# Adds to h in the gate stages moved from VectorE to GpSimd, gate norm and first norm summed by TensorE, three weight loads moved into GpSimd's walk

## The diff under test

- In the gate stages VectorE only multiplies the projection by the gate; GpSimd adds the product to h, under a semaphore of its own.
- The norm "gn", and "n0" of group 0, are summed by TensorE: after each square one matmul adds that chunk into the bank (eight matmuls a norm instead of seven adds on GpSimd and one matmul).
- GpSimd issues three weight loads ahead of its walk through ORDER; the next three (both halves of w_o and the first block of w_1), with the load of p, come after it has added the squares of group 1's first norm.
- In the q, k and v projections the head norm "hb" comes one or two jobs later, and group 0 takes five PSUM banks in turn instead of three.

```diff
--- before.py
+++ after.py
@@ -47,9 +47,14 @@
 
 
 
+def by_chunk(ph, gi):
+
+    return ph == "gn" or ph == "n0" and gi == 0
+
+
 def norm_tail(st, ph, gi, lag=0):
 
-    out = [[] for _ in range(lag)] + [[("nm", st, ph, gi), ("rs", st, ph, gi)]]
+    out = [[] for _ in range(lag)] + [([] if by_chunk(ph, gi) else [("nm", st, ph, gi)]) + [("rs", st, ph, gi)]]
     if not ph.startswith("fn"):
         out += [[("ap", st, ph, gi, c), ("ap", st, ph, gi, c + 1)] for c in range(0, 8, 2)]
     return out
...
@@ -106,21 +112,18 @@
                 out.append(([("vp", st, gi, 0 if halo else TPS)] + wait, 2048))
                 wait = []
         return out + [([], 1024), (wait, 0)]
-    chunks = [("kp", st, gi, p) for p in range(2)]
-    tiles = [0] if halo else list(tiles_of(*groups_of(st)[gi]))
-    cost = 8 * max(n, 128)
-    for c in chunks:
-        out.append(([c + (0,)] + wait + [c + (1,)], cost))
-        wait = [("hb",) + c]
-    for t in tiles:
-        out.append(([("vp", st, gi, t)] + wait, 8 * 256))
-        wait = []
-    if not halo:
-        for c in range(8):
-            q = ("qp", st, gi, c)
-            out.append(([q + (0,)] + wait + [q + (1,)], cost))
-            wait = [("hb",) + q]
-    out.append((wait, 0))
+    lag = 2 if gi == 0 else 1
+    for c in [("kp", st, gi, p) for p in range(2)]:
+        out.append(([c + (0,), c + (1,)], 8 * n))
+        wait.append(("hb",) + c)
+    for t in tiles_of(*groups_of(st)[gi]):
+        out.append(([("vp", st, gi, t)] + wait[:1], 8 * 256))
+        wait = wait[1:]
+    for q in [("qp", st, gi, c) for c in range(8)]:
+        due = len(wait) - lag + 1
+        out.append(([q + (0,)] + wait[:max(due, 0)] + [q + (1,)], 8 * n))
+        wait = wait[max(due, 0):] + [("hb",) + q]
+    out += [([w], 512) for w in wait]
     return out
 
 
@@ -199,10 +202,15 @@
         steps += wait.pop(0) if wait else []
         if l == 0 and dc >= 1:
             steps.append(("sq", st, "gn", gi, dc - 1))
+        if l == 0 and dc >= 2:
+            steps.append(("nm", st, "gn", gi, dc - 2))
         if dc == 7:
             steps += unslot(wait)
         out.append((steps, 10 * max(n, 128)))
-    return out, [[("sq", st, "gn", gi, 7)], []] + norm_tail(st, "gn", gi) if l == 0 else []
+    if l == 1:
+        return out, []
+    tail = norm_tail(st, "gn", gi)
+    return out, [[("sq", st, "gn", gi, 7)], [("nm", st, "gn", gi, 6)], [("nm", st, "gn", gi, 7)] + tail[0]] + tail[1:]
 
 
 def gate_bundles(st, l, tails):
@@ -261,7 +269,8 @@
     ng = len(grp)
     out = [("begin", st)]
     if st == 0:
-        out += [("sq", 0, "n0", 0, c) for c in range(8)]
+        for c in range(8):
+            out += [("sq", 0, "n0", 0, c), ("nm", 0, "n0", 0, c)]
         out += unslot(norm_tail(0, "n0", 0))
         out += merged((qkv_bundles(0, 0, 512), 40960), (rest_norm_bundles(0, "nh", "h"), 12800))
         out += flat(qkv_bundles(0, "h", 128, halo=True))
@@ -292,8 +301,10 @@
     gates, _ = gate_bundles(st, 1, tails)
     if not last:
 
+
         for c in range(8):
             gates[4 + c].append(("sq", 1, "n0", 0, c))
+            gates[6 + c].append(("nm", 1, "n0", 0, c))
         for i, slot in enumerate(norm_tail(1, "n0", 0)):
             gates[(13, 14, 14, 15, 15)[i]] += slot
     return out + unslot(gates)
...
@@ -414,20 +426,25 @@
         elif k == "sq":
             SQ.mark(s)
             region = (2 if s[3] == "h" else s[3], s[2].startswith("pn"))
-            if s[4] == 0:
+            if by_chunk(*s[2:4]):
+                nring += 1
+                RING[s] = nring
+                RINGREL[nring] = ("nm",) + s[1:]
+            elif s[4] == 0:
                 ACCREL[s] = user.get(region)
             else:
                 SU.mark(s)
                 nring += 1
                 RING[s] = nring
                 RINGREL[nring] = s if s[4] < 7 else ("nm",) + s[1:4]
-            if s[4] == 7 and region[1]:
+            if s[4] == 7 and region[1] and not by_chunk(*s[2:4]):
                 user[region] = s
         elif k == "cp":
             NA.mark(s)
         elif k == "nm":
             bank = 5 if s[2] == "nh" else 3 if s[2] in ("n0", "fn0") else 3 + s[3]
-            take(("rs",) + s[1:4], [bank])
+            if len(s) == 4 or s[4] == 0:
+                take(("rs",) + s[1:4], [bank])
             STAT.mark(s)
         elif k == "rs":
             RS.mark(s)
@@ -436,7 +453,7 @@
             user[2 if s[3] == "h" else s[3], False] = s
         elif k in ("kp", "qp"):
             if s[4] == 0:
-                take(s[:4], pool)
+                take(s[:4], [0, 1, 2, 6, 7] if s[2] == 0 else pool)
             else:
                 hb = ("hb",) + s[:4]
                 SQ.mark(hb)
@@ -450,7 +467,7 @@
             AD.mark(s)
             ADREL[AD.n] = ("job", s[1:])
         elif k == "vp":
-            take(s, pool)
+            take(s, [0, 1, 2, 6, 7] if s[2] == 0 else pool)
         elif k == "sc":
             take(s, [4, 5] if s[2] < 4 else [4, 5, 2])
             PU[s] = (pu // 2 % 4, pu % 2)
@@ -486,7 +503,7 @@
             take(s + ("p",), pool)
             take(s + ("g",), pool)
             AD.mark(s)
-            H.mark(s)
+            HG.mark(s)
             ADREL[AD.n] = ("h", s)
         elif k == "vv":
             take(s, pool)
...
@@ -784,14 +802,18 @@
         for s in ORDER:
             k, st = s[0], s[1]
             if k == "nm":
-                _, _, ph, gi = s
+                ph, gi = s[2:4]
                 n = span(st, gi)[1]
                 b, use = BANK["rs", st, ph, gi]
-                if use > 1:
+                chunk = s[4:]
+                if use > 1 and chunk in ((), (0,)):
                     pe.wait_ge(ev[b], use - 1)
-                last = ("sq", st, ph, gi, 7)
-                pe.wait_ge(sus, SU[last])
-                pe.matmul(pb[b][:, 0:n], ones_d[:], sqr[(RING[last] - 1) % 3][:, 0:n], start=True, stop=True).then_inc(stat, 1)
+                sq = ("sq", st, ph, gi) + (chunk or (7,))
+                if chunk:
+                    pe.wait_ge(sqs, SQ[sq])
+                else:
+                    pe.wait_ge(sus, SU[sq])
+                pe.matmul(pb[b][:, 0:n], ones_d[:], sqr[(RING[sq] - 1) % 3][:, 0:n], start=chunk in ((), (0,)), stop=chunk in ((), (7,))).then_inc(stat, 1)
             elif k in ("kp", "qp"):
                 _, _, gi, c, half = s
                 t0, n = span(st, gi)
@@ -1017,7 +1039,7 @@
                 elif how == "hid":
                     act.wait_ge(hids, HID[of])
                 else:
-                    act.wait_ge(hs, H[of])
+                    act.wait_ge(hgs, HG[of])
             return adr[(i - 1) % 3]
 
         act.wait_ge(cnl, 16)
@@ -1041,10 +1063,10 @@
                     b, use = BANK["wx", st, c, gi]
                     act.wait_ge(ev[b], use)
                 elif ph == "gn":
-                    act.wait_ge(hs, H["pg", st, 0, gi, c])
+                    act.wait_ge(hgs, HG["pg", st, 0, gi, c])
                 else:
                     act.wait_ge(hs, H["w2", st, int(ph[2]), c, gi])
-                if c == 0:
+                if c == 0 and not by_chunk(ph, gi):
                     if ph == "fn1" and st == NST - 1:
                         act.wait_ge(gst, 128)
                     if ph.startswith("pn"):
@@ -1071,7 +1093,7 @@
                 t0, n = span(st, gi)
                 r = rsview(ph, gi, t0, n)
                 b, use = BANK[s]
-                act.wait_ge(stat, STAT["nm", st, ph, gi])
+                act.wait_ge(stat, STAT[("nm", st, ph, gi) + ((7,) if by_chunk(ph, gi) else ())])
                 act.activation(r, pb[b][:, 0:n], AF.Ln, bias=epsb[:], scale=1.0).then_inc(ev[b], 1)
                 act.wait_ge(ev[b], use)
                 act.activation(r, r, AF.Exp, scale=(-1.0 if ph.startswith("fn") else -0.5)).then_inc(rss, 1)
@@ -1166,7 +1188,7 @@
             k, st = s[0], s[1]
             if k == "begin":
                 if st:
-                    dve.wait_ge(hs, H["pg", st - 1, 1, 1, 7])
+                    dve.wait_ge(hgs, HG["pg", st - 1, 1, 1, 7])
                 dve.memset(kz[64:128, 0::2, :], 0.0).then_inc(kvi, 1)
                 dve.memset(kz[0:64, 1::2, :], 0.0).then_inc(kvi, 1)
                 dve.memset(va[:, :, :, 64:65], 1.0).then_inc(kvi, 1)
@@ -1268,8 +1290,6 @@
                 r = adr[(AD[s] - 1) % 3]
                 dve.wait_ge(ev[bg], useg)
                 dve.tensor_tensor(r[:, 0:n], pb[b][:, 0:n], r[:, 0:n], ALU.mult).then_inc(ev[b], 1)
-                dve.wait_ge(ev[b], use)
-                dve.tensor_tensor(hT[:, dc, t0:t0 + n], hT[:, dc, t0:t0 + n], r[:, 0:n], ALU.add).then_inc(hs, 1)
             elif k == "vv":
                 _, _, gi, j, t = s
                 b, use = BANK[s]
@@ -1352,22 +1372,18 @@
             if i == 0:
                 for c in range(2):
                     pool.wait_ge(xl[0][c], 16)
-            if i == 3:
-                pool.dma_start(out=bias4[:], in_=cbias).then_inc(bl, 16)
```

(26 more changed lines are left out.)

## What the kernel has to compute

```python
def trunk(x, p, ...):
    h = x
    for i in range(2):
        n = rms_norm(h, g_mix[i])
        if i == 0:
            y = attention_mixer(n, ...)          # q, k, v projections; q and k normed per head; window 128
        else:
            y = gmlp_mixer(n, ...)               # gelu(n @ w_uv), v normed, spatial gating, @ w_out
        h = h + y
        n = rms_norm(h, g_ffn[i])
        h = h + jnp.square(jax.nn.relu(n @ ffn_w1[i])) @ ffn_w2[i]
        gate = jax.nn.sigmoid(rms_norm(h, g_ple[i]) @ ple_w_gate[i])
        h = h + gate * (p[i] @ ple_w_proj[i])    # the gate stage
```

## Where the time went without the edit

| | before |
|---|---|
| time, median of 3 runs | 2168.99 us (2168.3 to 2405.47) |
| time of the profiled execution | 2169.92 us |
| its span on the slowest core | 2168.8 us |
| TensorE matmuls busy | 1974.7 us, 91% |
| VectorE busy | 883.1 us, 41% |
| ScalarE busy | 767.9 us, 35% |
| GpSimd busy | 301.8 us, 14% |
| mean granted clock of TensorE, by core | 0.972 to 0.976 |
| chain that ended last | TensorE 78%, VectorE 6%, ScalarE 6%, issue 5%, GpSimd 2%, DMA 2% |

### Profiler output for the unedited kernel

One profiled execution on the slowest core, in us unless ns is written; L12 is line 12 of the kernel. 1 busy time (PEld: TensorE's weight loads), 2 busy tenths in 40 slices (PEclk: granted clock), 3 DMA queues, 4 the chain that ended last, 5 costly groups with the idle time before them and its releaser, 6 DMA issues.

```text
span 2168.8 us, 34696 instructions; the slowest of 8 cores (2161.9 to 2168.8 us)
## 1 busy us (share of the span) xinstructions
PE 1974.7 (91%) x11759; PEld 1008.3 (46%) x11759; DVE 883.1 (41%) x1751; ACT 767.9 (35%) x1585; POOL 301.8 (14%) x367
## 2 busy tenths in 40 slices
PE   0688999988999999999688799999799999999998
PEld 0345444434544444443245455554465555555544
DVE  1345342165465133227444244224645651243226
ACT  1565431044332243104565633103534322332113
POOL 1111100231000210122111200022300002100110
PEclk9989999999999999999888999999899999999999
DMA  8521544325433544436803053332164324433212
GB/s 173 102 40 21 81 76 78 64 34 90 77 62 71 93 78 78 78 68 160 157 4 67 3 95 60 71 57 44 32 117 92 64 46 86 79 67 71 51 38 88
DMA packets 39234, 157.96 MB, mean 73 GB/s; under 512 B 6280, under 2 KB 10760, under 8 KB 28552
## 3 DMA queue, kind: packets, MB, share of 16 engines
q0 software_dynamic: 22784, 129.15, 34.5%
q1 hardware_dynamic: 16280, 26.60, 4.2%
HBM read 273.86 MB, written 11.80 MB: 132 GB/s over the span
## 4 chain that ended last, share of the span: by engine, by line
PE 78%; DVE 6%; ACT 6%; issue 5%; POOL 2%; DMA 2%; ACTq 0%; DVEq 0%; SPq 0%; POOLq 0%
PE pb L927 21%; PE pb L937 21%; PE pb L991 8%; PE pb L961 8%; PE pb L969 7%; PE pb L814 3%; DVE nT L1182 2%; PE pb L953 2%; PE pb L917 2%; POOL rstd L1377 1%; DMA wr<-w_q 1%; DVE ad L1270 1%; ACT sq L1007 1%; PE pb L980 1%; PE pb L842 1%
## 5 line engine op out<-in xcount | busy, mean ns | idle before, releaser
L927 PE MATMUL pb<-nT,wr 128*128 128x512 bf16 (+1 forms) x2560 | 472.5, 348 | 0.2 <-ACT nT L1068 0.2
L937 PE MATMUL pb<-arena,wr 128*128 128x512 bf16 (+1 forms) x2560 | 471.9, 348 | 0.0
L927 PEld LDWEIGHTS pb<-nT,wr 128*128 128x128 bf16 x2560 | 229.1, 98 | 242.0 <-issue 0.5
L937 PEld LDWEIGHTS pb<-arena,wr 128*128 128x128 bf16 x2560 | 228.8, 98 | 241.9
L1251 DVE TENSOR_TENSOR arena<-ad 128x512 bf16<-128x512 f32 x320 | 191.6, 615 | 285.0 <-ACT ad L1117 285.0
L1117 ACT ACTIVATE ad<-pb 128x512 f32<-128x512 f32 x320 | 163.9, 532 | 300.0 <-PE pb L927 298.2
L1007 ACT ACTIVATE sq<-hT 128x512 bf16<-128x512 f32 (+1 forms) x203 | 112.9, 559 | 423.6 <-DVE hT L1262 349.7
L969 PE MATMUL pb<-nT,wr 128*128 128x512 bf16 (+1 forms) x960 | 193.6, 350 | 6.2 <-ACT arena L1145 6.2
L961 PE MATMUL pb<-wr,nT 128*128 128x384 bf16 x1088 | 184.5, 333 | 5.8 <-DVE nT L1182 5.8
L1260 DVE TENSOR_TENSOR tp<-pb,rstd 128x512 f32<-128x512 f32 (+1 forms) x80 | 48.9, 611 | 339.6 <-PE pb L937 339.3
L1377 POOL TENSOR_TENSOR rstd<-rstd,sq 128x512 f32<-128x512 f32 (+1 forms) x126 | 127.9, 1015 | 402.6 <-ACT sq L1007 397.6
(11 more groups left out here) (123 smaller groups left out, 1736.6 us busy)
## 6 DMA issues: line engine op xcount, KB each, us to landing
wr<-w POOLq DMA_DIRECT2D x64, 1024.0 KB, 8.8
wr<-w_v POOLq DMA_DIRECT2D x16, 768.0 KB, 7.7
wr<-w_u POOLq DMA_DIRECT2D x16, 768.0 KB, 7.0
wr<-w_x POOLq DMA_DIRECT2D x16, 768.0 KB, 6.9
hT<-xT SPq DMA_DIRECT2D x32, 256.0 KB, 8.7
wr<-w_g POOLq DMA_DIRECT2D x8, 1024.0 KB, 8.8
yT<-hT SPq DMA_DIRECT2D x32, 256.0 KB, 2.4
wr<-w_q POOLq DMA_DIRECT2D x4, 1024.0 KB, 13.6
```

The source lines that it names most:

```text
L927: ins = pe.matmul(out[:, 0:n], w[:, kc, f % 4 * 128:(f % 4 + 1) * 128], nT[:, kc, t0:t0 + n], start=(kc == 0), stop=(kc == 7))
L937: ins = pe.matmul(out[:, 0:n], w[:, f, :], hid[:, f, t0:t0 + n], start=(f == 0), stop=(f == 31))
```

## Measured

Faster: a run takes 1.1% less time than it did.

The changed kernel takes 2145.36 us (median of 4 runs) against 2168.64 us before, a ratio of 0.9891 with a 95% interval of 0.9869 to 0.9913. It is 23 us faster, where 52 us were forecast, and lies outside the stated range (2098 to 2142 us).

What follows compares the result with a forecast made beforehand. The prediction took TensorE, busy for 91% of the span, to bound the kernel. It summed 2169 - 31 (start) - 24 (multiply waits) + 8 (norm matmuls) - 5 (projections) = 2117 us, range 2098 to 2142 us.

Steps and rivals of the forecast that it cites:

- The start: First norm and projections at the kernel's start: TensorE sums the norm, work moves up to the next hold, -31 us.
- the next hold: At the start: after the first key projection ScalarE squares the halo's x, landing at 36.4 us; before, 67.85 us.
- The gates: Gate stages: -24 us from fewer waits on VectorE's multiply, +8 us for TensorE's extra norm matmuls.
- GpSimd's add fits into the 2.4 us that ten matmuls take: Gate stages: GpSimd's add to h, at 1.35 us for a like sum, fits within ten matmuls' time.
- The wait for the multiply: Gate stages: TensorE's 35.6 us of waits on VectorE's multiply fall to about 12 us, -24 us.
- GpSimd's adds and VectorE take each other's time: Strongest slower case: gate waits double (+36), late weight loads hold the output projection some 30 us; 2212 us; slower: chance 0.03.
- TensorE's sums of the gate norm: Five gate norms, seven more matmuls each, and one more norm between the stages, at 0.24 us each: about +8 us.
- The projections: Group 0's projections: five banks and a later head norm remove about half of 10.8 us of waits for squares, -5 us.

## Afterwards

### Why the prediction was wrong

**Main cause of the outcome.** The start, which is the whole gain. Before, GpSimd waited for the second group of x before it would sum the squares of the first norm, and TensorE began its projections at 62 us. With TensorE summing that norm and three weight loads out of GpSimd's way, it begins them at 20 us, and the next hold, ScalarE's square of the halo's x, is passed at 35.7 us instead of 67.85 us. With this part of the change alone the kernel took 2135.97 us, 33 us (1.45%) less than before. That is more than the whole change gains (2145.36 us, 23 us less): the other parts together cost 9 us.

**The start, forecast at -31 us: right**, in mechanism and size (-33 us). The forecast took the next hold, not the first engine that was set free, and so it didn't count the 42 us by which TensorE starts earlier. With the start alone the lead over the kernel before is 31.0 us after the first attention stage and 34.3 us at the end, so some 3 us of the 33 come later; where from was not looked into.

**The gates, forecast at -24 us for the adds moved to GpSimd and +8 us for TensorE's sums of the norm, -16 us in all: wrong, and each term in its sign.** The kernel with start and gates changed and the projections as before took 2137.93 us, 2 us more than with the start alone. The step that failed most is "GpSimd's add fits into the 2.4 us that ten matmuls take". It fits into GpSimd's time, but not beside VectorE's: two norm applications take 1.41 us alone and 2.41 us while GpSimd adds. VectorE, freed of an add of 0.7 to 0.9 us per chunk (128 of h's 1024 columns for 512 tokens), lost 1.0 us per chunk again, and stayed what sets the chunk: 2.89 us before, with the add on VectorE, and 2.93 us after, with the add on GpSimd. Over the whole kernel its norm applications were busy 128.0 us instead of 98.1 us. The four gate stages took 199.3 us before and 196.6 us after, 2.7 us less. The wait for the multiply did fall as forecast (35.6 to 12.4 us), but it turned into a wait of the norm's matmul for the squares; moved one chunk later, that matmul waited less (25.9 to 11.5 us), the multiply's reader waited more (12.4 to 26.1 us), and the time fell by 2.5 us. With the adds put back on VectorE the kernel took 2138.55 us, 7 us less. With GpSimd adding 16 of 512 columns, so that nothing runs beside the applications for long, the gate stages took 182.9 us, 16.4 us less than before: the forecast had priced an add that disturbs nobody. It had named this mechanism ("GpSimd's adds and VectorE take each other's time") as the strongest way to end slower, but with waits on the multiply that double; they fell, and the time went elsewhere.

The Trainium skill's page "SBUF — State Buffer", section "Who interferes with whom", says that a VectorE instruction with two inputs in on-chip memory contends with a GpSimd instruction that reads there, one of the two being held up. The trace agrees: the applications, which read h and the norm's factor there, slow from 0.74 to 1.24 us on average in the first gate stage, while the multiply, whose one input is a PSUM bank, stays at 0.68 us.

**TensorE's sums of the gate norm, forecast at +8 us, gained instead.** With only their place changed, from GpSimd to TensorE, and the add left on VectorE, the four gate stages went from 198.3 to 190.8 us. The forecast counted the extra matmuls and put at nothing what GpSimd's sums had cost: beside them VectorE's add to h took 0.86 us in a steady chunk, and without them 0.69 us, so that a chunk went from 2.89 to 2.73 us. That is part of the 7.5 us; 5.3 of them lie in the third gate stage, where the granted clock rose from 0.89 to 0.97, and how they divide between shorter waits and the clock stays open.

**The projections, forecast at -5 us: wrong in sign.** The forecast looked at group 0 alone, where it was right: five PSUM banks and the later head norm save 6 us there (2131.5 us with group 0 changed, 2137.93 us with all projections as before), and the waits of the head norm's matmul for ScalarE, that at the halo's x left out, fell from 10.8 to 6.3 us. But the change makes the head norm later in group 1 too, which still has three banks. Its value projections wait for a key projection's bank, 2.70 and 3.37 us in the second stage in place of 1.41 us, and the matmuls after such waits run at the lower clock (eight in 1.87 us instead of 1.03 us). With group 1 alone put back the kernel took 2131.5 us, 14 us less than the changed kernel.

**The sum, by what the runs measured:** start -33; group 1's later head norms +14; group 0's banks and norms -6; the add on GpSimd +7; what remains, about -5, is left for TensorE's sum of the gate norm. Together -23 us. That last term was not run by itself, but the 7.5 us by which it shortens the gate stages has the same sign and a like size. Each of the others is the difference of two kernels, most of them run at different times, when the kernel before took 2168.6 to 2169.2 us, so a term is good to a microsecond or two (an estimate from these differences).

### What to carry to other kernels

Before work moves to GpSimd, look at what VectorE does at that moment: here its two-operand instructions on on-chip memory slowed, the add that was taken from it came back as slower neighbours, and only the chunk's period told, not the wait that vanished. Look the other way too: taking the norm's sums off GpSimd shortened the gate stages by 7.5 us, more matmuls included, and giving it the adds to h lengthened them by 5.8 us. Making a consumer later is a change in how long buffers are held: count the banks of every group it applies to. And after a hold at the start is lifted, price the gain by the next engine that must wait for something, not by the first one that starts.

### What the runs showed of the hardware

- A GpSimd add of 128x512 f32 stretched two VectorE norm applications from 1.41 to 2.41 us, and itself took 1.64 us; a multiply with one input in PSUM kept its 0.68 us.
- Before, a GpSimd sum of squares of the same shape (1.36 us) stretched a VectorE add of 128x512 from 0.69 to 0.86 us.
- Short stands of TensorE cost more than their own length here: two waits of 2.70 and 3.37 us went with a granted clock of 0.74 over 27 us, where one wait of 1.41 us went with 0.81 over 19.2 us.
